# Order of the three partial products in each weight unit of a two-block transformer kernel, and the semaphores that they wait for

### What does this kernel compute?

```python
h = rms_norm(x, norm_mix[l])
proj = jnp.einsum('btd,dn->btn', h, w_in[l])
...
x = x + jnp.einsum('btd,de->bte', merged, w_out[l])
h = rms_norm(x, norm_ffn[l])
gate_up = jnp.einsum('btd,df->btf', h, w_ffn_in[l])      # D_FF 5632, twice
x = x + jnp.einsum('btf,fd->btd', jax.nn.silu(ff_gate) * ff_up, w_ffn_out[l])
...
# second block: adaptive norm, three kinds of attention, then
o = jnp.concatenate([o_n, o_m], axis=-1) @ w_o[l]
f = jnp.square(jax.nn.relu(h @ w_up[l])) @ w_down[l]     # D_FF_2 8192
x = x + gate_f[:, None, :] * rms_norm_2(f, post_norm_ffn[l])
```

### What does the change do?

Within a unit the three products are now three passes over all tiles. The first two, which read only `whi`, stand behind a wait for `w_hi`; the third, which reads `wlo`, stands behind the old wait for `unit_done`. The number of matmuls, their operands and their shapes stay as they are; each unit has one wait more.

```diff
                 for u in range(units):
                     if ready:
                         ready(u)
+                    v = pl.v % NSPLIT
+                    def products(x, w, start, stop):
+                        for k in range(KU):
+                            kt = k0 + u * KU + k
+                            first = start and u == 0 and k == 0
+                            last = stop and u == units - 1 and k == KU - 1
+                            wt = w[:, v, k * GCOL:(k + 1) * GCOL]
+                            for m in range({"A": GT, "AB": 2, "B": 0}[mode]):
+                                ins = mm(a[:, m * T:(m + 1) * T], wt[:, m * P:(m + 1) * P], x[:, kt],
+                                         first and m % 2 == 0, last)
+                            for t in range({"A": 0, "AB": TT, "B": TT}[mode]):
+                                n = T if mode == "AB" else GCOL
+                                at = GCOL + t * n if mode == "AB" else t * n
+                                ins = mm(a[:, at:at + n], x[:, kt, t * P:(t + 1) * P], wt[:, GCOL - n:],
+                                         first and (mode == "B" or t == 0), last)
+                        return ins
+                    pe.wait_ge(S("w_hi"), pl.v + pl.ov + 1)
+                    products(xh, whi, True, False)
+                    products(xl, whi, False, False)
                     pe.wait_ge(S("unit_done"), pl.u + pl.ou + 1)
-                    for k in range(KU):
-                        ...
-                        for m in range({"A": GT, "AB": 2, "B": 0}[mode]):
-                            o, c = a[:, m * T:(m + 1) * T], slice(m * P, (m + 1) * P)
-                            mm(o, wh[:, c], xh[:, kt], first and m % 2 == 0, False)
-                            mm(o, wh[:, c], xl[:, kt], False, False)
-                            ins = mm(o, wl[:, c], xh[:, kt], False, last)
-                        for t in range({"A": 0, "AB": TT, "B": TT}[mode]):
-                            ...
-                            mm(o, xh[:, kt, tk], wh[:, c], first and (mode == "B" or t == 0), False)
-                            mm(o, xl[:, kt, tk], wh[:, c], False, False)
-                            ins = mm(o, xh[:, kt, tk], wl[:, c], False, last)
-                    ins.then_inc(S("w_used"), 1)
+                    products(xh, wlo, False, True).then_inc(S("w_used"), 1)
```

More of the change, by code:

```diff
@@ L1095, in group @@
                         ready(u)
-                    pe.wait_ge(S("unit_done"), pl.u + pl.ou + 1)
-                    for k in range(KU):
[L1098 to L1101, removed]
-                        for m in range({"A": GT, "AB": 2, "B": 0}[mode]):
-                            o, c = a[:, m * T:(m + 1) * T], slice(m * P, (m + 1) * P)
-                            mm(o, wh[:, c], xh[:, kt], first and m % 2 == 0, False)
-                            mm(o, wh[:, c], xl[:, kt], False, False)
-                            ins = mm(o, wl[:, c], xh[:, kt], False, last)
-                        for t in range({"A": 0, "AB": TT, "B": TT}[mode]):
-                            n = T if mode == "AB" else GCOL
-                            at = GCOL + t * n if mode == "AB" else t * n
-                            o, c, tk = a[:, at:at + n], slice(GCOL - n, GCOL), slice(t * P, (t + 1) * P)
-                            mm(o, xh[:, kt, tk], wh[:, c], first and (mode == "B" or t == 0), False)
-                            mm(o, xl[:, kt, tk], wh[:, c], False, False)
-                            ins = mm(o, xh[:, kt, tk], wl[:, c], False, last)
```

### What does the profiler show before the change?

One profiled execution on the slowest core, in us unless ns is written; L12 is line 12 of the kernel. 1 busy time (PEld: TensorE's weight loads), 2 busy tenths in 40 slices (PEclk: granted clock), 3 DMA queues, 4 the chain that ended last, 5 costly groups with the idle time before them and its releaser, 6 DMA issues.

```text
span 2784.2 us, 41253 instructions
## 1 busy us (share of the span) xinstructions
PE 2703.6 (97%) x15472; PEld 2382.4 (86%) x15472; DVE 1763.7 (63%) x2081; ACT 1222.7 (44%) x1462; POOL 11.6 (0%) x15
## 2 busy tenths in 40 slices
PE   6999999999999999999999899999879999999998
PEld 6999999999888888888888799987768888888886
DVE  6666654545777777677667666775665565555565
ACT  4444444454454343434443544444444443443443
POOL 0000000000000000000000000000000000000000
PEclk9999999999999999999999999999989999999999
DMA  6865554455778777777777576663646666666664
GB/s 213 261 202 165 153 166 130 156 187 180 257 260 265 249 243 248 246 248 244 247 244 246 159 210 208 205 206 129 209 136 211 205 208 215 210 213 207 207 218 132
DMA packets 304415, 577.70 MB, mean 207 GB/s; under 512 B 17584, under 2 KB 27968, under 8 KB 304016
## 3 DMA queue, kind: packets, MB, share of 16 engines
q1 hardware_dynamic: 303392, 571.65, 64.8%
q0 software_dynamic: 880, 4.02, 0.5%
HBM read 573.49 MB, written 2.11 MB: 207 GB/s over the span
## 4 chain that ended last, share of the span: by engine, by line
PE 95%; DVE 3%; ACT 1%; DMA 1%; issue 1%; DVEq 0%; SPq 0%; ACTq 0%
PE acc L1084 86%; PE W L1084 7%; PE W L1147 1%; DVE wlo L1522 1%; PE W L1253 0%; ACT arena L544 0%; DMA raw<-in_w_in 0%; DVE hL L1583 0%; ACT whi L508 0%; DVE arena L1619 0%; DMA arena<-in_xT 0%; DVE arena L2121 0%; DVE arena L1706 0%; DMA raw<-in_w_ada 0%; DVE arena L1589 0%
## 5 line engine op out<-in xcount | busy, mean ns | idle before, releaser
L1522 DVE TENSOR_TENSOR wlo<-raw,whi 128x1024 fp32r<-128x1024 f32 x888 | 1081.7, 1224 | 834.2 <-ACT whi L508 833.4
L508 ACT ACTIVATE whi<-raw 128x1024 fp32r<-128x1024 f32 x888 | 934.4, 1059 | 1240.8 <-PE acc L1084 1070.0
L1084 PE MATMUL acc<-whi,hH 128*128 128x512 f32 (+1 forms) x1728 | 674.5, 390 | 12.5 <-issue 6.5
L1084 PE MATMUL acc<-wlo,hH 128*128 128x512 f32 (+1 forms) x1728 | 668.3, 387 | 0.0
L1084 PE MATMUL acc<-whi,hL 128*128 128x512 f32 (+1 forms) x1728 | 667.8, 386 | 0.0
L1084 PE MATMUL acc<-hH,whi 128*128 128x256 f32 x1664 | 483.7, 291 | 8.7 <-DVE wlo L1522 8.7
L1084 PE MATMUL acc<-hL,whi 128*128 128x256 f32 x1664 | 473.7, 285 | 0.0
L1084 PE MATMUL acc<-hH,wlo 128*128 128x256 f32 x1664 | 473.6, 285 | 0.0
L1084 PEld LDWEIGHTS acc<-whi,hH 128*128 128x128 f32 x1728 | 326.3, 189 | 78.0 <-issue 12.2
L1084 PEld LDWEIGHTS acc<-wlo,hH 128*128 128x128 f32 x1728 | 326.0, 189 | 66.3
L1084 PEld LDWEIGHTS acc<-whi,hL 128*128 128x128 f32 x1728 | 326.4, 189 | 64.2 <-issue 0.2
(11 more groups left out here) (196 smaller groups left out, 1676.3 us busy)
## 6 DMA issues: line engine op xcount, KB each, us to landing
raw<-in_w_in SPq DMA_DIRECT2D x264, 512.0 KB, 4.3
raw<-in_w_ada SPq DMA_DIRECT2D x192, 512.0 KB, 4.6
raw<-in_w_ffn_in SPq DMA_DIRECT2D x176, 512.0 KB, 4.5
raw<-in_w_up SPq DMA_DIRECT2D x128, 512.0 KB, 4.4
raw<-in_w_down SPq DMA_DIRECT2D x128, 512.0 KB, 4.4
raw<-in_w_ffn_out SPq DMA_DIRECT2D x88, 512.0 KB, 4.8
raw<-in_w_out SPq DMA_DIRECT2D x32, 512.0 KB, 4.7
raw<-in_w_o SPq DMA_DIRECT2D x32, 512.0 KB, 4.4
```

The costliest lines, as they stand in the source:

```text
L508: act.activation(whi[:, v], raw[:, s], ACT.Copy).then_inc(S("w_hi"), 1)
L1084: return pe.matmul(o, l, r, start=start, stop=stop, skip_group_check=True)
L1522: dve.tensor_tensor(wlo[:, v], raw[:, s], whi[:, v].bitcast(F32), ALU.subtract)\
```

### What were the times without the change?

| | |
|---|---|
| time, median of 3 runs | 2785.69 us (2781.23 to 2872.13) |
| profiled execution: its own time | 2786.35 us |
| profiled execution: span | 2784.2 us |
| granted TensorE clock, mean | 0.986 |
| busy: TensorE matmul / weight load | 97% / 86% |
| busy: VectorE / ScalarE | 63% / 44% |
| HBM read | 573.49 MB, 207 GB/s |

### Faster or slower?

Change in run time: -0.21%.

| | before | after |
|---|---|---|
| median of 22 runs each | 2785.76 us | 2778.69 us (2774.13 to 2783.36) |
| ratio, 95% interval | | 0.9979 [0.9973, 0.9985] |
| profiled execution, span | 2784.2 us | 2776.1 us |
| TensorE without a matmul (span less busy) | 80.6 us | 78.1 us |
| granted clock, mean, profiled execution | 0.986 | 0.989 |

The kernel is faster by 0.21%, 5.9 us by the ratio (4.2 to 7.5). That is clear of the noise and far under 2%. The medians lie 7.1 us apart; the ratio compares fast runs alone and so leaves out one run of 2872.13 us of the kernel before.

A forecast was written before the change was run, and what follows sets the result against it. TensorE was taken to bound the kernel; 1.3 us at the start plus 3 to 4 us from the other four waits made about 5 us off 2785.7, so 2781 us, range 2770 to 2794.

The forecast's parts named there:

- TensorE bounds the kernel and its pace stays: Whole chain: matmuls busy 97% of the span; pace stays 2.73 us a unit in mode B, 2.88 in mode A.
- The feared cost of a second wait in each unit: All 880 units: a 189 ns weight load laid bare in each, giving 2952 us; slower by over 2%: 0.04.
- At the start only one subtraction leaves the path: Chain start: 1.13 us off the first unit's path, fifth unit released 1.24 us earlier; overlapping, taken as 1.3 us.
- The other four waits: TensorE's waits for the subtraction besides the longest: 6.5 us together, high-part products covering part, 3 to 4 us gained.

### Why was the prediction right, and the step that missed?

**The main cause.** The kernel is 0.21% faster because TensorE starts the first two passes of a handful of units on ScalarE's rounding alone, while VectorE is late with the subtraction: at the start (1.3 us), in the i columns, a part of the first block's `w_in` (1.2 us), and in the second feed-forward layer (4.1 us, of which 2.6 are matmuls that no longer run at the low clock). In the trace of the changed kernel 2.5 us of this are lost again in the first feed-forward layer. With the new order of the products but both waits at the unit's start the kernel took 2785.18 us against 2784.37 before (ratio 1.0005 [0.9996, 1.0014]). With the change in 11 of 880 units it took 2779.68 us (0.9984 [0.9975, 0.9993]), and with it in the 869 others 2783.95 us (0.9997 [0.9987, 1.0006]). How the gain divides among the places rests on the traces alone; no run has the change in one place only.

**TensorE bounds the kernel and its pace stays.** Right. 240 matmuls of mode B take 54.56 us in both kernels and 96 of mode A 11.51 us. The record of a 512-column matmul lasts 390 ns and the next begins 227 ns after its start, so each finds its predecessor still running, and the order within the unit does not show. The feared cost of a second wait in each unit, up to 166 us if it laid one weight load bare, did not come. The Trainium skill, "TensorE: Matmul & The Clock Gate", section "Architectural detail: the array is 16× 32×32, not 1× 128×128", says that TensorE's queue can pull weight loads ahead of matmuls in flight. The trace of the changed kernel agrees: the first of four weight loads begins at 1199.97 us, 0.22 us before the matmul that uses it, while an earlier matmul still runs, and across the met waits the pace stays at 227 ns.

**At the start only one subtraction leaves the path: 1.3 us forecast.** Right: the first unit also needs the low activations from VectorE, and of the 8.1 us wait 6.8 us stay as a wait for those. The fifth unit is released by the rounding, without the 1.24 us of the subtraction behind it. From the first norm's reciprocal to the unbroken run of matmuls it is 20.52 us instead of 21.78, 1.26 us less, in both kernels with the new form in the first units.

**The other four waits, 6.5 us together, give 3 to 4 us by what the two high passes can cover.** This is the step that missed. One of the four, 0.6 us of the fifth unit at the start, was already in the 1.3 us; the three others have 5.9 us (0.9, 1.4 and 3.6), and they missed in different directions.
- The wait of 0.9 us in the i columns gave 1.2 us. The wait's row counts only from the end of the last matmul's record; from start to start the gap was 1.32 us instead of 0.23, and the first matmul behind it took 0.33 us to the next instead of 0.23.
- The wait of 1.4 us in the first feed-forward layer vanished, and gave nothing. TensorE came earlier to the first turn of the activations, which waits for VectorE's product of gate and up columns, and stood there for 2.1 us in the changed kernel and for 1.6 us with the change in the 869 units that include this one. Of the four kernels that keep the 1.4 us wait three have none there, and one has 0.7 us. The stretch took 106.64 us with the 869 units and 108.66 with the change, against 105.96 to 106.89 us in the four that keep the wait (106.14 in the kernel before), so the first figure shows no gain and the second a loss of 2.5 us. In the changed kernel the clock also fell behind its 2.1 us (0.91 and 0.92 in two windows of 10 us), and the 216 matmuls there took 50.36 us instead of 49.00. In both traces a chain over transfers, the rounding and VectorE sets that point, so TensorE can't keep what it wins 40 us ahead of it.
- The wait of 3.6 us in the second feed-forward layer became one of 2.1 us, 1.44 us less, and the place gave 4.1 us. The other 2.6 us are the clock's: it was at 1.2 GHz for much of the 24 matmuls behind the long standstill (8.35 us) and at 2.4 GHz behind the shorter one (5.71 us). The price of a standstill was read from the wait's row alone; the slow matmuls behind it belong to it.

In the traces the start, the i columns and the second feed-forward layer give 6.6 us together, and in the changed kernel's trace the first feed-forward layer takes back 2.5 us, which leaves 4.0. How often the clock falls there in other runs is not known; without any loss there it would be the 6.6. Measured were 5.9 us (4.2 to 7.5), and forecast about 5. That the forecast lies so near is partly luck: it left out the 2.6 us of the clock and counted a gain where there was none.

**That the clock is an effect of the standstill's length.** Shown in part. With ten useless matmuls in the standstill, and the real work no earlier, the following 24 matmuls took 5.74 us at a clock of 1.00. The three other kernels that kept the 3.6 us standstill all show a fall there (24 matmuls in 8.35, 8.34 and 7.34 us), and neither of the two that cut it to 2.1 us does. The length alone does not decide it, though: behind the 2.1 us in the first feed-forward layer of the changed kernel the clock did fall, and elsewhere it fell with no standstill at all. The mean granted clock over the runs goes with the standstill in the second feed-forward layer. With the long standstill kept it is 0.9874 (33 runs of the kernel before), 0.9868 (11 with both waits first) and 0.9872 (11 with the change in the 869 units). With it cut or filled it is 0.9883 (22 with the change), 0.9884 (11 with the change in 11 units) and 0.9885 (11 with the ten matmuls). A difference of 0.001 is, as an estimate, 5.6 us at half clock in a span of 2784, near the 6.8 us of the trace. The time with the ten matmuls, 2781.5 us, is not clear of no change (0.9994 [0.9985, 1.0003]), so the 2.6 us rest on traces and on that mean. The Trainium skill, "TensorE: Matmul & The Clock Gate", section "Terms", prices time at a lowered clock by one less the share of pulses passed. By that, as an estimate, the 6.8 us at 1.2 GHz in the trace of the kernel before would cost 3.4 us; the trace has 2.6, as 1.2 of the 6.8 us lie in the window that holds the standstill, where hardly a matmul ran.

**What the two spans show beyond that does not go with the change.** Between 423 and 483 us the span of the kernel before lost 4.6 us to the changed kernel's, in matmul pieces such as 10.21 against 8.73 us. Windows there, of the kernel before and of the changed one:

```profile
425.00:435.00 10.00, 10.00 (x73) 0.83 0.32 95
```

```profile
422.00:432.00 10.00, 10.00 (x85) 1.00 0.42 130
```

The kernel with the change in 11 units has the same clock falls there as the kernel before (0.83 and 0.77 in its windows, 103 matmuls in 15 us both times), and still has the gain:

```profile
423.00:433.00 10.00, 10.00 (x73) 0.83 0.36 101
443.00:458.00 15.00, 15.00 (x103) 0.77 0.54 171
```

So the 8.1 us between the two spans are more than the change is worth; the 5.9 us come from 22 runs of each kernel.

### What carries over to other kernels?

To let an engine start on the half of its operands that is ready first pays only where it stands still for the other half: count those waits (here 5 in 880 units), ask what else each of them needs, and put the new form where they are. Follow each gain to the next point that another engine sets, for there it may be lost. Where TensorE stands still, look whether the matmuls behind the standstill are slow and price them with it, by their own rows. Compare places between fixed points over several traces before a difference of two spans is believed.

### What did the runs show of the hardware that was not expected?

- The clock fell without any standstill. Between 425 and 435 us of the kernel before TensorE was busy for 10.00 of 10 us, yet the granted clock was 0.83 and 73 matmuls fitted in where 85 did in the changed kernel's. This stage has small attention products between units of mode A. All six traces have such falls there, between 424 and 478 us, one to three of them, at changing places.
- Three passes over four output tiles and three products in a row on one tile run at the same pace, 120 ns (256 columns) and 227 ns (512 columns) from matmul to matmul, so accumulating into one PSUM tile in direct succession showed no cost.
- A standstill of 2.1 us in the second feed-forward layer left the clock at 2.4 GHz, in both traces that have it; one of 3.6 us was followed by a fall in all three. But one of 2.1 us in the first feed-forward layer was followed by a fall in the one trace that has it (0.91 over the 10 us that hold it, 0.92 over the next 10), and one of 1.6 us at the same point in another trace was not (1.00).
- The row of a wait understated what the wait cost: the row of 0.9 us went with 1.2 us of lost time, since it starts at the end of the last matmul's record, 0.39 us after that matmul's start, where the next one would have started after 0.23 us.
